# Two scan directions of a linear attention in one product per level, taken head by head

**Profiler page.** The page is one execution under the profiler, slowest core; times in us unless marked ns, Lnnn a source line. Parts: engine busy times, 40 slices in busy tenths (PEclk is TensorE's granted clock), DMA queues, the critical chain, the costliest instruction groups (busy, mean ns, idle before and its releaser), DMA issues.

```text
span 1877.4 us, 21965 instructions
## 1 busy us (share of the span) xinstructions
PE 1661.4 (88%) x7870; PEld 1179.6 (63%) x7870; DVE 1091.1 (58%) x1830; ACT 846.1 (45%) x1355; POOL 159.8 (9%) x126
## 2 busy tenths in 40 slices
PE   5899989798999994999999499988899949999994
PEld 3686567536676662677776278556478836777773
DVE  3403398737513333999998330487451148999982
ACT  3321144425402333787876352144340147787772
POOL 0540000002000002000000444000100010000000
PEclk9899999989999996999999699998899978999997
DMA  9988665411001434899999313181402547999962
GB/s 350 322 285 260 212 223 191 151 65 46 1 29 61 179 132 154 324 394 382 389 408 366 135 45 104 45 294 40 151 13 90 224 187 289 388 389 401 396 268 76
DMA packets 92501, 397.11 MB, mean 212 GB/s; under 512 B 5452, under 2 KB 10246, under 8 KB 80134
## 3 DMA queue, kind: packets, MB, share of 16 engines
q1 hardware_dynamic: 85382, 370.87, 53.3%
q10 hardware_dynamic: 3584, 12.58, 2.1%
q0 software_dynamic: 3456, 12.58, 1.8%
HBM read 338.35 MB, written 57.67 MB: 211 GB/s over the span
## 4 chain that ended last, share of the span: by engine, by line
PE 79%; DVE 12%; DMA 3%; ACT 3%; issue 2%; POOL 1%; SPq 0%; POOLq 0%; DVEq 0%; ACTq 0%
PE banks L682 14%; PE banks L690 14%; PE banks L1030 6%; PE banks L1031 6%; PE banks L1032 6%; PE banks L1061 3%; PE banks L1062 3%; PE banks L1063 3%; PE banks L808 3%; PE banks L660 2%; PE banks L896 2%; PE banks L877 2%; DVE arena L1786 1%; PE banks L632 1%; PE banks L1010 1%
## 5 line engine op out<-in xcount | busy, mean ns | idle before, releaser
L1030 PE MATMUL banks<-W_r,arena_r 128*96 128x512 f32 x384 | 156.5, 407 | 3.4 <-ACT arena_r L1368 3.4
L1975 DVE TENSOR_TENSOR W_r<-W,H_r 128x1024 fp32r<-128x1024 f32 x128 | 148.2, 1221 | 2.5 <-ACT OL_r L1358 1.7
L682 PE MATMUL banks<-H,W 128*128 128x256 f32 (+2 forms) x448 | 132.3, 454 | 6.3 <-DVE H L1636 3.7
L808 PE MATMUL banks<-arena 128*128 128x128 f32 x672 | 107.5, 304 | 32.8 <-DVE arena L1786 32.4
L808 PEld LDWEIGHTS banks<-arena 128*128 128x128 f32 x672 | 91.1, 208 | 63.7 <-issue 47.9
L1358 ACT ACTIVATE H_r<-W 128x1024 fp32r<-128x1024 f32 x128 | 124.9, 1055 | 0.0
L682 PEld LDWEIGHTS banks<-H,W 128*128 128x128 f32 (+1 forms) x448 | 83.9, 189 | 52.5 <-issue 42.0
L1859 DVE TENSOR_TENSOR arena<-banks,arena 128x512 f32<-128x512 f32 (+1 forms) x32 | 17.8, 558 | 169.9 <-ACT arena L1314 169.9
L1031 PE MATMUL banks<-H_r,arena_r 128*96 128x512 f32 x256 | 104.0, 406 | 0.0
L1032 PE MATMUL banks<-H_r,arena_r 128*96 128x512 f32 x256 | 103.3, 404 | 0.0
L1314 ACT ACTIVATE arena<-banks 128x512 f32<-128x512 f32 (+1 forms) x32 | 15.7, 491 | 193.9 <-PE banks L690 113.1
(11 more groups left out here) (326 smaller groups left out, 3847.3 us busy)
## 6 DMA issues: line engine op xcount, KB each, us to landing
W<-in_w_gate_e SPq DMA_DIRECT2D x32, 2048.0 KB, 13.0
W<-in_w_mod SPq DMA_DIRECT2D x24, 2048.0 KB, 8.0
W<-in_w_in SPq DMA_DIRECT2D x18, 2048.0 KB, 9.4
W<-in_w_up_e SPq DMA_DIRECT2D x16, 2048.0 KB, 12.8
W<-in_w_down_e SPq DMA_DIRECT2D x16, 2048.0 KB, 11.9
VG<-in_w_up_e SPq DMA_DIRECT2D x16, 2048.0 KB, 13.1
arena<-in_w_down_e SPq DMA_DIRECT2D x16, 2048.0 KB, 11.5
slots_out<-rope_sb SPq DMA_DIRECT2D x5, 6144.0 KB, 55.8
```

Source lines behind the costliest of these rows:

```text
L682: x = mm(o[0:m, cols], w[:, k, c0:c0 + m], rhs[:, k, cols], start=(k == 0), stop=(k == kt - 1))
L808: x = mm(o[:, s], QKd[:, n % 2, s], QKd[:, n % 2, s], start=True, stop=True)
L1030: mm(o, xsT_hi[p][:, k, :], lo[:, k, :], start=(k == 0), stop=False)
L1975: vv.tensor_tensor(w_lo[name][p][:, w], w_raw[name][p][:, w], w_hi[name][:, w].bitcast(F32), ALU.subtract) \
```

**Timings so far.**

| what | before |
|---|---|
| median of 3 runs | 1879.83 us |
| profiled execution / its span | 1879.23 / 1877.4 us |
| busy: TensorE, VectorE, ScalarE | 1661.4, 1091.1, 846.1 us |
| 210 to 360 us (levels of layer 0): TensorE, VectorE, ScalarE busy | 130.6, 129.9, 60.7 us |
| 1230 to 1320 us (levels of layer 1): TensorE, VectorE, ScalarE busy | 74.5, 72.5, 41.4 us |

**Computes.**

```python
def forget_gate(f_pre, lb):
    f = lb + (1.0 - lb) * jax.nn.sigmoid(f_pre)
    return jnp.log(f), 1.0 - f
...
    def step(state, inp):
        qc, kc, vc, lc = inp
        bcum = jnp.cumsum(lc, axis=2)
        o_inter = jnp.einsum('bhtk,bhkv->bhtv', qc * jnp.exp(bcum), state)
        diff = bcum[:, :, :, None, :] - bcum[:, :, None, :, :]
        decay = jnp.exp(jnp.where(mask[:, :, None], diff, -jnp.inf))
        att = jnp.einsum('bhtk,bhtsk,bhsk->bhts', qc, decay, kc)
        o = o_inter + jnp.einsum('bhts,bhsv->bhtv', att, vc)
        blast = bcum[:, :, -1:, :]
        new_state = (jnp.exp(bcum[:, :, -1, :])[..., None] * state
                     + jnp.einsum('bhsk,bhsv->bhkv', kc * jnp.exp(blast - bcum), vc))
        return new_state, o
...
    ocf, oxf = hgrn2_direction(qc4, ic4, hg(ffc), qx4, ix4, hg(ffx), lb_f, False)
    ocb, oxb = hgrn2_direction(qc4, ic4, hg(fbc), qx4, ix4, hg(fbx), lb_b, True)
    a_x = hgrn2_readout(oxf + oxb, gx, hg_norm_g)
```

**Modification.** Both directions of a level go into one product. Keys and queries of both directions, decayed, lie in one pair of operands, and one mask of both halves copies the result; the diagonal of both directions is summed in PSUM and starts the attention matrix by a copy of ScalarE. There are 28 steps per layer, head outermost, and each head's states, outputs and norms follow inside the loop. The low-rank projections are cut into pieces of two products, one behind each level product. The modulation weights in the layers use one buffer instead of two (a unit every 2 steps in layer 0, every 3 in layer 1), since the exponentials use the other. In the opening, the first two modulation products stand among the sums of squares, the small vectors are loaded from ScalarE's queue, the later constants are loaded behind the q weights, and the low part of the first weight unit of each layer is taken by VectorE instead of GpSimd. The router's logits are computed in four groups of 32 columns of TensorE and summed by the product that turns them.

```diff
-STEPS = [(m, h) for m in LEVELS for h in range(HEADS)]
+
+
+NL = len(LEVELS)
+STEPS = [(h, m) for h in range(HEADS) for m in LEVELS]
+NS = len(STEPS)
...
+LOW_RANK = [("dq", 0), ("dq", 1), ("dq", 2), ("ckv", 0), ("ckv", 1), ("kpe", 0), ("kpe", 1)]
...
+def mod_place(l):
+
+
+    apart = (2, 3)[l]
+    return {1 + apart * u: u for u in range(len(MODS_IN[l]))}
...
-            (("g", l), 0, w_in("g", CH), ("g", l, 3)), (("dq", l), 1, w_in("dq", QR), ("out", l, 1, 3)),
-            (("dkv", l), 2, w_in("dkv", KVR + ROPE), ("out", l, 1, 3)), *mods(MODS_IN[l], (3, 0)),
+            (("g", l), 0, w_in("g", CH), ("out", l, 3)), (("dq", l), 1, w_in("dq", QR), ("out", l, 3)),
+            (("dkv", l), 2, w_in("dkv", KVR + ROPE), ("out", l, 3)), *mods(MODS_IN[l], (3,)),
...
+        Ex = W[:, 0, 0:3584]
+        Kd = W[:, 1, 3072:4096].rearrange("p (d t) -> p d t", d=2)
+        kdT = W[:, 2, 2304:3072].rearrange("p (d c t) -> p d c t", d=2, c=3)
+        state = W[:, 2, 3072:3840].rearrange("p (d c t) -> p d c t", d=2, c=3)
+        Qe = [W[:, 0, 3584:4096], O[:, 3, :]]
...
+        def decays(n, l, m, queries):
+
+
+            first, apart = (m, EX_APART - m) if queries else (0, EX_APART + m)
+            start = n % 3 * 2 * EX_APART + first
+            both = Ex[:, start:start + 2 * apart].rearrange("p (d x) -> p d x", d=2)[:, :, 0:T - first_token(l)]
+            return both.rearrange("p d (b u) -> p d b u", u=2 * m)[:, :, :, 0:m]
...
-            sum_squares(("ssq1", 0), 0, "sq1", slice(0, T))
-            for i, unit in enumerate(MODS_EARLY):
+            def products(i):
+
                 for k in range(KD):
-                    mod_product(unit, k)
-                if i:
-                    mod_turn(MODS_EARLY[i - 1])
-            mod_turn(MODS_EARLY[-1])
+                    mod_product(MODS_EARLY[i], k)
+
+
+            o = claim(("ssq1", 0))
+            for k in range(KD):
+                pe.wait_ge(*at("sq1", 0, k + 1))
+                x = mm(o, ones[:, :], SQ[:, k % 2, :], start=(k == 0), stop=(k == KD - 1))
+                if k < KD - 1:
+                    x.then_inc(S("sq1_used", 0), 1)
+                if k == 3:
+                    products(0)
+                if k == 5:
+                    products(1)
+                    mod_turn(MODS_EARLY[0])
+            full(x, ("ssq1", 0))
+            products(2)
+            mod_turn(MODS_EARLY[1])
+            products(3)
+            mod_turn(MODS_EARLY[2])
+            mod_turn(MODS_EARLY[3])
...
-                for k in range(3):
-                    project(("dq", l, k), ("dq", l), QR, k * P, P, some, ready="h_back" if k == 0 else None)
-                for k in range(2):
-                    project(("ckv", l, k), ("dkv", l), KVR + ROPE, k * P, P, every)
-
-                project(("kpe", l, 0), ("dkv", l), KVR + ROPE, KVR - NOPE, QK, every)
-                o = claim(("kpe", l, 1))
-                pe.wait_ge(*at("kpe_sw", l, 1))
-                for k in range(KD):
-                    x = mm(o[0:QK, NCTX:T], kpe_pad[:, k * ROPE:k * ROPE + QK], H[:, k, NCTX:T],
-                           start=(k == 0), stop=(k == KD - 1))
-                full(x, ("kpe", l, 1))
...
-                    for n in range(len(STEPS)):
-                        mod_at(l, ("lev", d, n))
-                        o = claim(("lev", l, d, n))
-                        pe.wait_ge(*at("qk_ready", l, d * len(STEPS) + n + 1))
-                        for c in tiles:
-                            s = slice(c * P, (c + 1) * P)
-                            x = mm(o[:, s], QKd[:, n % 2, s], QKd[:, n % 2, s], start=True, stop=True)
-                        full(x, ("lev", l, d, n))
...
+                def low_rank(n):
+
+
+                    name, i = LOW_RANK[n // 4]
+                    turn = (name, l, i)
+                    if n % 4 == 0:
+                        claim(turn)
+                        landed((("dq" if name == "dq" else "dkv"), l))
+                        if turn == ("kpe", l, 1):
+                            pe.wait_ge(*at("kpe_sw", l, 1))
+                    o = banks[:, bank[turn], :]
+                    for k in range(n % 4 * 2, n % 4 * 2 + 2):
+                        pe.wait_ge(*at("h_back", l, k + 1))
+                        at_ends = dict(start=(k == 0), stop=(k == KD - 1))
+                        if name == "dq":
+                            x = mm(o[:, some], slot(("dq", l), QR)[:, k, i * P:(i + 1) * P], H[:, k, some], **at_ends)
+                        elif name == "ckv":
+                            x = mm(o[:, every], slot(("dkv", l), KVR + ROPE)[:, k, i * P:(i + 1) * P], H[:, k, every], **at_ends)
+                        elif i == 0:
+                            x = mm(o[0:QK, every], slot(("dkv", l), KVR + ROPE)[:, k, KVR - NOPE:KVR + ROPE], H[:, k, every], **at_ends)
+                        else:
+                            x = mm(o[0:QK, NCTX:T], kpe_pad[:, k * ROPE:k * ROPE + QK], H[:, k, NCTX:T], **at_ends)
+                    if n % 4 == 3:
+                        full(x, turn)
...
+                def take_outputs(h):
+
+                    o = claim(("out", l, h))
+                    pe.wait_ge(*at("att_in", l, (h + 1) * NL))
+                    pe.wait_ge(*at("qe_ready", l, 2 * h + 2))
+                    pe.wait_ge(*at("state", l, 2 * h + 2))
+                    for c in tiles:
+                        s = slice(c * P, (c + 1) * P)
+                        passed = [(d, ORDER[d].index(c)) for d in range(2) if ORDER[d].index(c)]
+                        x = mm(o[:, s], V[:, c, h * P:(h + 1) * P], att[:, h % 2, s], start=True, stop=not passed)
+                        for d, i in passed:
+                            x = mm(o[:, s], state[:, d, i - 1, :], Qe[d][:, s], start=False, stop=((d, i) == passed[-1]))
+                    full(x, ("out", l, h))
...
+                diagonal(0)
+                for n, (h, m) in enumerate(STEPS):
+                    j = n % NL
+                    o = claim(("lev", l, n))
+                    pe.wait_ge(*at("qk_ready", l, n + 1))
+                    for c in tiles:
+                        s = slice(c * P, (c + 1) * P)
+                        x = mm(o[:, s], KQ[:, n % 2, 0, s], KQ[:, n % 2, 1, s], start=True, stop=True)
+                    full(x, ("lev", l, n))
+                    low_rank(n)
+                    mod_at(l, n)
+                    if j == 3 and h:
+                        take_outputs(h - 1)
+                    if j in (3, 4):
+                        turn_keys(h, j - 3)
+                    if j in (5, 6):
+                        add_states(h, j - 5)
+                    if j == 6 and h:
+                        sum_output_squares(h - 1)
+                    if j == 6 and h + 1 < HEADS:
+                        diagonal(h + 1)
+                take_outputs(HEADS - 1)
+                sum_output_squares(HEADS - 1)
...
-                    x = mm(o[0:NE, some], wr[:, k, :], H[:, k, some], start=(k == 0), stop=(k == KD - 1))
+
+                    x = mm(o[k % 4 * 32:k % 4 * 32 + 32, some], wr[:, k:k + 2, :].rearrange("p k n -> p (k n)"), H[:, k, some],
+                           start=(k < 4), stop=(k >= 4))
...
-                    x = nc.tensor.transpose(o[:, i * NE:(i + 1) * NE], scoreT[0:NE, t * P:(t + 1) * P], ident[0:NE, 0:NE])
+                    x = mm(o[:, i * NE:(i + 1) * NE], scoreT[:, t * P:(t + 1) * P], fold[:, 0:NE], start=True, stop=True)
...
+                for n, (h, m) in enumerate(STEPS):
+                    j = n % NL
+                    act.wait_ge(*at("exponent", l, n + 1))
+                    fn(decays(n, l, m, False), decays(n, l, m, False), ACT.Exp, scale=-1.0)
+                    fn(decays(n, l, m, True), decays(n, l, m, True), ACT.Exp).then_inc(S("decay", l), 1)
+                    if j == 0 and h:
+                        decay_of_queries(h - 1, 1)
+                    if j in (1, 2):
+                        act.wait_ge(*at("kd_exponent", l, 2 * h + j))
+                        fn(Kd[:, j - 1, :], Kd[:, j - 1, :], ACT.Exp, scale=-1.0).then_inc(S("kd_decay", l), 1)
+                    if j == 1:
+                        o = read(act, ("diag", l, h))
+                        act.wait_ge(*at("h_back", l, KD))
+                        fn(att[:, h % 2, some], o[:, some], ACT.Copy).then_inc(S("diag_in", l), 1)
+                        if h >= 2:
+                            rsqrt(o_factors[:, h - 2, some], ("ossq", l, h - 2), l, "o_rs", P, some, 2 * h - 4)
+                    if j in (2, 3) and h + 1 < HEADS:
+                        log_gates(h + 1, j - 2)
+                    if n % 4 == 1 and 5 <= n < 25:
+                        take_low_rank(n // 4 - 1)
+                    if n - 2 in mod_place(l):
+                        take_mod(MODS_IN[l][mod_place(l)[n - 2]])
+                    if j == 5 and h:
+                        take_output(h - 1)
+                    if j in (5, 6):
```

(216 more changed lines are left out.)

382 lines of the change are left out of this document (110 added, 272 removed).

**Effect.** The kernel now needs 1.2% less time.

The kernel after takes 1855.17 us (median of four runs, 1852.94 to 1862.91) against 1879.41 us before: a ratio of 0.9876, 95% interval 0.9838 to 0.9914. That is 24 us less, where 62 were forecast. The profiled execution took 1852.94 us, with a span of 1850.8 us.

What follows compares the result with a forecast made beforehand. TensorE and VectorE, both nearly full in layer 0's levels, were taken as the bound, with TensorE alone pacing the projections. Gains of 27 (layer 0), 20 (layer 1), 8 (opening), 5 and 2 us (logits) sum to 62: 1818 us, range 1788 to 1848.

Steps and rivals of the forecast that it cites:

- the rate of the busier engine, 5.5 us a step: Layer 0 levels: TensorE and VectorE near equal, waiting for each other now and then, 5.5 us a step rather than 5.
- the strongest way to the other side: Single modulation buffer: TensorE waits for each of 20 loads, steps grow to 8 us, both layers' gain lost, about 1895 us.
- Layer 0's linear attention: Stage from 171 to about 390 us ends near 362, with 12 us of starting and 25 of ending: 27 us less.
- level products 33.2 us instead of 66.1: Layer 0: level products halved, from 66 us in the window to 33 us.
- TensorE busy for 145.7 us from 171 to 345, where 150 were forecast: Layer 0 from 171 us on: some 150 us for TensorE, 33 of levels, 46 of projections, the rest other work.
- VectorE had 122.2 us to do instead of 140: Layer 0: 3.3 us a step, 93 us in 28 steps against 106; with scans, gates and keys about 140 us.
- Layer 1: Layer 1's linear attention, with half the queries: 20 us gained.
- The opening: Opening, modulated input on the chain at 46.1 us: earlier modulation products and weights give 8 us.
- The router: Logits, 9.7 us in layer 0, fall by some 5 us there and 2 us in layer 1.

**Why the forecast had the direction right and the size wrong.**

**The main cause.** The kernel became only 24 us faster, where 62 were forecast, because TensorE stood still for 37.1 us in layer 0, waiting for the first modulation weights of the level steps. Those 2 MB lay in SyncE's queue behind two fills of the expert slots, 12.6 MB, and landed 43.7 us after their issue. With the fills queued behind a later weight unit, and nothing else changed, that load took 15.5 us, TensorE did not wait for it, and the kernel took 1816.8 us: 0.9657 of the kernel before on the same chip, against 0.9876 with the fills in place. The same move in the kernel before left it at 1879.5 us (0.9981). There the same load took 52.5 us, and TensorE had 46 us of low-rank projections and 9 us of other work to do before it needed it.

**The step that failed.** The forecast let the levels of layer 0 start 12 us after the input projections and then run at the rate of the busier engine, 5.5 us a step. It asked what each engine had to do, and not when the weights would be there, now that TensorE came to the first modulation product 49 us earlier than before (at 178.2 instead of 226.95 us) and the load was issued 2.8 us earlier (at 171.43 instead of 174.18 us). The chain of the kernel before shows no wait there, since the work in front hid the load. Its issues did show it: the load was issued behind 12.31 us of issuing fills and landed at 226.7 us, just ahead of its use. The forecast named waits for modulation weights as the strongest way to the other side, but as many small ones from the single buffer; what came in the kernel after was one large one from the queue's order, in layer 0 alone, beside a few of the small kind.

**How near the rest of the sum was.** With the fills moved the kernel took 1816.8 us, and 1818 had been forecast for the kernel after. That the two meet is in part luck, since the terms are not those of the forecast: in that kernel's trace the opening gained 14.7 us instead of 8 and layer 0's linear attention 33.4 instead of 27. The gains of that trace sum up to 72 us and not to 62, as it is of an execution 9 us faster than the median.

**Layer 0's linear attention.** Forecast 27 us shorter, measured 9.9 us longer; with the fills moved it was 33.4 us shorter (from 65.39 to 344.57 us, 279.2 instead of 312.6). The rest of the working held there: level products 33.2 us instead of 66.1, the 28 of them 5.5 us apart on average, and TensorE busy for 145.7 us from 171 to 345, where 150 were forecast. VectorE had 122.2 us to do instead of 140, so the two were less near to equal than forecast.

**What hiding the projections is worth.** With the fills moved and the low-rank projections put back ahead of the steps, the kernel took 1894.1 us (ratio 1.0067): 77 us more than with the projections between the steps, and slower than the kernel before. Their own time is 47 us in layer 0 and 36 us in layer 1, so hidden between the steps they cost next to nothing, and the steps without them were no shorter (152.3 us from the first level product of layer 0 to the 28th, against 148.3). One reason stands in the trace: in front of the steps the projections cover no modulation load after the first, so six loads of 8.1 to 9.0 us stood on the chain of layer 0 instead of two, at a lower clock. So the single buffer does set the pace, but only where nothing else lengthens the steps. It follows too that the halved level products, with one buffer instead of two and the projections in front, gained nothing: layer 0's linear attention took 335.6 us so, against 312.6 in the kernel before. What they give with two buffers was not tried.

**Layer 1.** Forecast 20 us, measured 15.9. One load of 7.99 us stood on the chain there, as one of 7.76 us did before. The layer has no fills, and that it gained while layer 0 lost fits the same cause. With the fills of layer 0 moved, and the code of layer 1 the same, the trace gives 19.3 us, so a miss of 4 us is no more than two executions differ by.

**The opening.** Forecast 8 us, measured 14.2: the size was off. Two parts add up to it by the traces. The first is that the weights of the input projection landed at 37.5 us instead of 42.5. They were asked for at 22.5 us instead of 33.0, and ScalarE began the squares at 13.7 us instead of 21.1, where it had waited 7.95 us for the input of an exponential of the gates' constants that now comes later. Asked for at 26.1 us, with the modulation products behind the sums, they landed at 37.6 all the same, so the time of asking does not set the 37.5, and no run shows what does. The second is that from the landing to the first product it took 3.7 us instead of 12.8; the trace suggests that this is the split of the first unit's rounding among the tiles and the scaling of the input ahead of it, but neither was taken back alone. That the first modulation products stand among the sums had no visible part in it: with them behind the sums the second input projection started at 66.02 us against 65.39. And little of the 14.2 us reached the wait of layer 0: the two fills ahead of it were issued 2.4 us earlier than before, and with the opening 2.3 us longer, in the kernel that had the subtraction back on GpSimd, the wait still ended at 215 us.

**The router.** Forecast 5 and 2 us, measured 3.8 and 1.5: the logits took 5.92 us on the chain of layer 0 instead of 9.68, and 3.44 us in layer 1 instead of 4.92. The stretch to the end, in which the latter lie, was not measurably shorter (0.1 us).

The Trainium skill's page "DMA: Bandwidth & Descriptors", section "Queues, rings and completion order", says that on each DMA engine the descriptors of one queue are taken in the order of its ring. The traces agree: the same 2 MB took 43.7 us from issue to landing behind 12.6 MB of fills and 15.5 us without them.

**What to carry to other kernels.**

Before work is taken out from in front of a stage, look at what else it gave time to: list the loads that the stage needs first, with their issue times and what lies ahead of them in the same queue, and set them against the new time of need. Bulk transfers that nobody waits for soon belong behind the loads that are needed next. A gain ahead of a wait whose end is set by a queue is lost in that wait, so the queue is mended first. Work that is moved in between short steps can cost next to nothing there, where the steps wait for loads in any case.

**What the runs showed of the hardware that was not expected.**

VectorE was stretched several times over beside GpSimd's subtraction. In the kernel before, the gain factors and the scaling of the input, with GpSimd beside them:

```profile
43.70 9.81 POOL L1474 TENSOR_TENSOR W_r<-W,arena_r 128x1024 fp32r<-128x1024 f32 x4 [42.73 <-ACT arena_r L1186]
...
43.91 2.18 DVE L1577 SCALAR_TENSOR_TENSOR gainA<-modT,vecs 128x16 f32<-128x16 f32 x1
46.12 8.50 DVE L1614 TENSOR_SCALAR H<-H,gainA,modT 128x256 f32<-128x256 f32 x6
```

The first takes 2.18 us here and 0.18 us in the kernel after; single operations of the scaling took up to 2567 ns, where the median is 404 ns. With the subtraction back on GpSimd in the kernel after, single operations were stretched again (a subtraction of VectorE took 2.43 us instead of 0.68), but the kernel took 1854.6 us (ratio 0.9846) and was not slower. The opening there was only 2.3 us longer; in its trace the input's first two tiles had been scaled before GpSimd began. The Trainium skill's page "SBUF — State Buffer", section "Who interferes with whom", says that a VectorE operation with two SBUF inputs contends with a GpSimd operation that reads SBUF, that one in a two-port mode contends with GpSimd too, and that there the one that issues later is blocked fully; the stretches in the traces, of about one GpSimd operation each (9.81 us for four), agree.

TensorE's granted clock was lower where it stood still between its pieces of work: 0.78 from 220 to 380 us in the kernel with the fills moved and the projections ahead of the steps, where it was busy 116 of 160 us, against 0.92 from 171 to 215 us and 1.00 from 215 to 330 us with the projections in between, where it was busy 135 of 159. A modulation product of 16 pieces took 2.8 to 3.7 us on the chain in the first case, and 1.9 us where the clock was full. So the work that filled the gaps went with a higher clock as well.
